# Block 0 projected first, the sample's rows behind it in column groups, and the sample's normalisation moved into a value phase

## What was changed

Order of the row groups: `ORDER` becomes block 0, 1, 2, 3, then the sample. Both the sample's rows and block 0's are turned before the first projection matmul. Block 0 is projected while the weights land. Behind it, the sample is projected by 64 matmuls of 8 rows, four at a time on four column groups of TensorE, into banks 5 and 6. ACT copies the result to a staging tile, SP stores it to DRAM (`raw_dram`). In the value phase of block 0, when 40 value rows have been used, SP loads it again, with `w_k`, into seven places that then no longer serve the gathers of that phase (19 places before row 40, 12 after); DVE and ACT do the sample's normalisation there, and TensorE its two small pieces at value positions 64 and 72. In the last value phase the turn of the sample's expert numbers moves from position 110 to 101, `S_U` from 112 to 110, `S_V` from 120 to 119.

```diff
+SAMPLE_PLACES, SAMPLE_PLACES_END = [160, 164, 176, 180, 64, 68, 72], 40
-S_U, S_V = 112, 120
+EXPERTS_S_AT, S_U, S_V = 101, 110, 119
...
-        ORDER = [SBLK] + list(range(NB))
+        ORDER = list(range(NB)) + [SBLK]
+        XROWS = [BD] + [P] * NB
+
+        def projected(t, i, w=512):
+
+            if t == NB:
+                return raw[0:BD, 512 * i:512 * i + w]
+            return ps[0:P, i, 0:w]
...
+            if q == P + SAMPLE_PLACES_END:
+                queue = [e for e in queue if e[0] not in SAMPLE_PLACES]
...
+            sp.wait_ge(raw_out, 128)
+            sp.wait_ge(top_done, 2)
+            sp.wait_ge(v_used, SAMPLE_PLACES_END)
+            sp.dma_start(raw[0:BD, :], raw_dram).then_inc(raw_in, 16)
+            sp.dma_start(wkS, w_k).then_inc(raw_in, 16)
+            store_rows(NB)
...
+            def stage_sample():
+                act.wait_ge(s_proj, 1)
+                for j in range(4):
+                    rows = slice(32 * j, 32 * j + BD)
+                    nc.scalar.activation(stage[rows, 0:512], ps[rows, 5, :], ACT.Copy)
+                    last = nc.scalar.activation(stage[rows, 512:512 + TAIL // 4], ps[rows, 6, 0:TAIL // 4], ACT.Copy)
+                last.then_inc(s_staged, 1)
...
             top_experts(1)
             open_gates(1)
+            tail_and_keys(NB)
+            queries_and_keys(NB)
...
             turn_x(0)
-            pe.wait_ge(xnT_done, 1)
-            for c in range(DC):
+            turn_x(1)
+            pe.wait_ge(xnT_done, 2)
+            for c in range(DC - 2):
                 pe.wait_ge(win_in[c], 16)
                 for i in PROJ_ORDER:
                     project_in(0, i, c)
...
+            for c in range(DC):
+                for j in range(4):
+                    T_.matmul(ps[32 * j:32 * j + BD, 5, :], xsT[:, BD * c:BD * c + BD], win[:, c, 512 * j:512 * j + 512],
+                              start=(c == 0), stop=(c == DC - 1), tile_position=(0, 32 * j), skip_group_check=True)
+                w = TAIL // 4
+                for j in range(4):
+                    last = T_.matmul(ps[32 * j:32 * j + BD, 6, 0:w], xsT[:, BD * c:BD * c + BD],
+                                     win[:, c, 2048 + w * j:2048 + w * j + w], start=(c == 0), stop=(c == DC - 1),
+                                     tile_position=(0, 32 * j), skip_group_check=True)
+            last.then_inc(s_proj, 1)
             turn_latents_in(0)
...
+            for t in (1, 2):
                 pe.wait_ge(fv_done, t)
                 for c in range(DC):
                     project_in(t, 3, c)
                 pe.wait_ge(tail_read, t)
                 for c in range(DC):
                     project_in(t, 2, c)
-                turn_heads(t - 2, range(0, 4))
+                if t == 1:
+                    sum_decays(0)
+                    pe.wait_ge(const2_in, 16 * 4)
+                    pe.wait_ge(s_staged, 1)
+                    expand_latents(0)
+                else:
+                    turn_heads(t - 1, range(0, 4))
                 for c in range(DC):
                     project_in(t, 4, c)
-                turn_heads(t - 2, range(4, 8))
+                if t == 2:
+                    turn_heads(t - 1, range(4, 8))
                 pe.wait_ge(head_read, t)
                 for c in range(DC):
                     project_in(t, 0, c)
-                heads_turned(t - 2)
-                turn_x(t + 1)
+                if t == 1:
+                    turn_heads(0, range(8))
+                heads_turned(t - 1)
+                turn_x(t + 2)
...
-            v_phase(0)
+            v_phase(0, {64: lambda: turn_latents_in(NB), 72: lambda: expand_latents(NB)})
...
-                      S_U - 2: turn_experts_s}
+                      EXPERTS_S_AT: turn_experts_s}
```

More of the change, by code:

```diff
@@ L128, in build @@
         x_first = part(48, D)
-        Vs = part(66, 512)
-        sq = [part(72, 2048)] * NB + [part(157.25, 2048)]
+        stage = part(64, 512 + TAIL // 4)
+        sq = [part(72, 2048)] * (NB - 1) + [part(157.25, 2048), part(64, 2048)]
+        raw = part(160, WIN)
+        wkS = part(72, 512)
+        pe9s = [pe9] * NB + [part(169.75, 288).rearrange("p (h d) -> p h d", h=9)]
+        rp9s = [rp9] * NB + [part(170.875, 288).rearrange("p (h d) -> p h d", h=9)]
+        rts = [rt] * NB + [part(172, 288).rearrange("p (i h d) -> p i h d", i=2, h=9)]
+        Qks = [Qk] * NB + [part(173.25, QW)]
+        Kks = [Kk] * NB + [part(178.375, QW)]
         wo_ch = [part(80 + 4 * c, D) if c < 4 else part(128 + 4 * (c - 4), D) for c in range(DC)]
@@ L195, in build @@
         QKB = [7, 5, 6, 7, 5, 6, 7, 5]
-        KVB = [5, 5, 5, 5, 2]
+        KVB = [5, 5, 5, 2, 5]
         OPB = [5, 6, 6, 6]
@@ L236, in build @@
         mrep = sb("mrep", [P, 256])
+        xsT = sb("xsT", [P, DC * BD])
         ptab = sb("ptab", [1, BD * NPG], I32)
@@ L283, in build @@
         proj_ps = sem("proj_ps")
+        raw_out = wo_late_in
+        raw_in = const_in
         sq_done = sem("sq_done")
@@ L360, in build @@
         s_sum = sem("s_sum")
+        s_staged = s_sum
         s_op = sem("s_op")
@@ L365, in build @@
         s_q = sem("s_q")
+        s_proj = s_q
         s_qr = sem("s_qr")
@@ L488, in store_rows @@
                 if b == SBLK:
-                    sp.dma_start(qs_dram, Qk[0:n, :]).then_inc(s_rows, 16)
-                    sp.dma_start(ks_dram, Kk[0:n, :]).then_inc(s_rows, 16)
-                    sp.dma_start(vs_dram, Vs[0:n, :]).then_inc(s_rows, 16)
+                    sp.dma_start(qs_dram, Qks[t][0:n, :]).then_inc(s_rows, 16)
+                    sp.dma_start(ks_dram, Kks[t][0:n, :]).then_inc(s_rows, 16)
+                    sp.dma_start(vs_dram, projected(t, 3)).then_inc(s_rows, 16)
                     sp.dma_start(cs_dram, ckvn[0:n, :]).then_inc(s_rows, 16)
             load_x(2)
+            sp.wait_ge(s_staged, 1)
+            for j in range(4):
+                sp.dma_start(raw_dram[:, 512 * j:512 * j + 512], stage[32 * j:32 * j + BD, 0:512]).then_inc(raw_out, 16)
+                w = TAIL // 4
+                sp.dma_start(raw_dram[:, 2048 + w * j:2048 + w * j + w],
+                             stage[32 * j:32 * j + BD, 512:512 + w]).then_inc(raw_out, 16)
+            load_x(3)
             store_rows(0)
-            load_x(3)
+            load_x(4)
             store_rows(1)
-            load_x(4)
             store_rows(2)
-            store_rows(3)
             def load_wq_quarter(i):
@@ L522, in _ @@
             load_wq_quarter(3)
-            store_rows(4)
+            store_rows(NB - 1)
             sp.wait_ge(sc_ps, 4)
@@ L633, in free_place @@
                 elif before == "queries_s":
-                    pool.wait_ge(s_q, 1)
+                    pool.wait_ge(s_q, 2)
                 else:
@@ L718, in x_squares @@
             def x_squares(t):
-                m = ROWS[ORDER[t]]
+                m = XROWS[t]
                 if t == 1:
@@ L724, in x_squares @@
                     act.wait_ge(x_in, 16 * max(t, 1))
-                if t > 1:
-                    act.wait_ge(proj_ps, 5 * (t - 1))
-                nc.scalar.activation(xn_flat[t % 2][0:m, :], x_of[t][0:m, :], ACT.Square,
+                if t > 2:
+                    act.wait_ge(proj_ps, 5 * (t - 2))
+                junk = part(64, D) if t == 2 else xn_flat[t % 2]
+                nc.scalar.activation(junk[0:m, :], x_of[t][0:m, :], ACT.Square,
                                      accum_out=ssa[0:m, 0:1]).then_inc(sumsq, 1)
@@ L733, in tail_group_norms @@
                 n = ROWS[b]
[L734 to L740, removed]
+                if b < NB:
+                    act.wait_ge(proj_ps, 5 * t + (5 if t == NB - 1 else 1))
+                    nc.scalar.activation(V[0:n, b, 512:1024], projected(t, 3), ACT.Copy).then_inc(fv_done, 1)
+                    act.wait_ge(proj_ps, 5 * t + (5 if t == NB - 1 else 2))
+                else:
+                    act.wait_ge(raw_in, 48 + 32)
+                nc.scalar.activation(sq[t][0:n, 1024:1536], projected(t, 2), ACT.Square)
+                if b < NB:
+                    act.wait_ge(proj_ps, 5 * t + (5 if t == NB - 1 else 3))
+                nc.scalar.activation(sq[t][0:n, 1536:1952], projected(t, 4, 416), ACT.Square).then_inc(sq_done, 1)
                 rms(n, 34, 16)
@@ L748, in query_squares @@
                 for i in range(2):
-                    act.wait_ge(proj_ps, 5 * t + 4 + i)
-                    nc.scalar.activation(sq[t][0:n, 512 * i:512 * i + 512], ps[0:n, i, :], ACT.Square)
+                    if t < NB:
+                        act.wait_ge(proj_ps, 5 * t + 4 + i)
+                    nc.scalar.activation(sq[t][0:n, 512 * i:512 * i + 512], projected(t, i), ACT.Square)
             def copy_latents(t):
@@ L759, in copy_rotated @@
                 act.wait_ge(rp_done, t + 1)
[L760 to L763, removed]
+                q3 = Qks[t][0:n, 0:H * KM].rearrange("p (h d) -> p h d", h=H)
```

(139 more changed lines are left out.)

56 lines of the change are left out of this document (30 added, 26 removed).

## The program it belongs to

```python
proj = jnp.einsum('btd,de->bte', rmsnorm(x, g_attn), w_in)          # 1024 -> 2472 columns
q_nope, q_pe, ckv, kpe, fq, fk, fv, f_logit = split(proj)           # each normalised, the pe parts rotated
kv = jnp.einsum('bsr,re->bse', ckv_all, w_ukv)                      # latents expanded to keys and values
x = x + W_o[groupnorm(mla_heads) | groupnorm(fox_heads)]            # causal attention; the sample reads its cache
# PEER: per token 8 heads x 16 experts out of 16384, chosen by product keys
u = peer_u[expert]                                                   # 128 rows of 1024 per token
act = gelu(einsum('thkd,td->thk', u, xb))
y = einsum('thk,thkd->td', gate * act, peer_v[expert])
```

## The kernel as it stood

| what | value |
|---|---|
| time, median of 3 runs | 2242.89 us (2238.61 to 2243.33) |
| the profiled execution: its own time, its span | 2242.21 us, 2240.4 us |
| mean granted TensorE clock, share of full speed | 0.856 |
| PE busy | 1682.7 us (75%) |
| DVE, ACT, POOL busy | 1121.7 us (50%), 384.0 us (17%), 1218.3 us (54%) |
| bytes read from HBM | 775.80 MB, 349 GB/s over the span |

### One profiled run, no edit

How to read it: one execution, slowest core, us unless ns; L and a number is a source line. 1 busy time by engine, 2 the same in 40 slices (tenths; PEclk the granted TensorE clock), 3 DMA queues, 4 the chain that set the end, 5 groups by cost and what they waited for, 6 DMA issues and landing times.

```text
span 2240.4 us, 31659 instructions
## 1 busy us (share of the span) xinstructions
PE 1682.7 (75%) x11199; PEld 707.8 (32%) x11199; DVE 1121.7 (50%) x2717; ACT 384.0 (17%) x812; POOL 1218.3 (54%) x1076
## 2 busy tenths in 40 slices
PE   8999888795789687789999777787666323236896
PEld 2455766440113343433334333331111000001221
DVE  2544798889305776391006676771000455552272
ACT  1222253311001122311213222310000000000110
POOL 0000074667777688466668787666233544454765
PEclk9999997888999888899999888899788655557997
DMA  5005395899999999999999999999999999999998
GB/s 230 23 21 181 118 372 205 313 408 407 393 409 378 381 377 399 379 353 395 399 399 391 397 399 399 399 367 391 402 401 401 409 404 404 404 405 393 410 385 310
DMA packets 258554, 784.77 MB, mean 350 GB/s; under 512 B 36593, under 2 KB 45450, under 8 KB 254938
## 3 DMA queue, kind: packets, MB, share of 16 engines
q0 software_dynamic: 150784, 547.43, 62.8%
q1 hardware_dynamic: 106442, 231.08, 27.6%
q10 hardware_dynamic: 1168, 4.23, 0.5%
HBM read 775.80 MB, written 6.81 MB: 349 GB/s over the span
## 4 chain that ended last, share of the span: by engine, by line
DMA 36%; PE 27%; POOL 16%; issue 7%; DVE 7%; SPq 7%; ACT 1%; DVEq 0%; POOLq 0%; ACTq 0%
POOL arena L650 15%; DMA arena<-peer_v,idxT 15%; DMA arena<-peer_u,eidx 14%; PE ps L1726 7%; PE ps L2039 6%; DMA arena<-vn_pool 5%; DVE arena L1488 3%; PE ps L2101 3%; PE ps L1966 2%; SPq L564 2%; SPq L567 2%; SPq L562 2%; PE ps L1955 1%; POOL arena L661 1%; PE ps L1841 1%
## 5 line engine op out<-in xcount | busy, mean ns | idle before, releaser
L650 POOL DMA_INDIRECT arena<-peer_u,eidx x512 | 642.9, 1256 | 626.7 <-PE ps L1955 275.1
L1488 DVE CUSTOM_DVE_ANT_0 arena<-arena 128x1024 f32<-128x1024 f32 x512 | 619.6, 1223 | 679.2 <-DMA arena<-peer_u,eidx 676.9
L650 POOL DMA_INDIRECT arena<-peer_v,idxT x512 | 521.6, 1019 | 359.8 <-PE ps L2039 252.6
L2039 PE MATMUL ps<-arena 128*32 128x512 f32 x2048 | 545.6, 638 | 100.7 <-DMA arena<-peer_v,idxT 97.8
L2101 PE MATMUL ps<-arena 128*128 128x512 f32 x512 | 291.0, 696 | 79.5 <-DMA arena<-kpe_pool 77.5
L2170 PE MATMUL ps<-arena 128*32 128x512 f32 x512 | 105.5, 895 | 264.3 <-DMA arena<-vn_pool 263.9
L990 ACT ACTIVATE arena<-ps 128x512 f32<-128x512 f32 x256 | 152.8, 597 | 519.8 <-PE ps L2101 519.7
L2039 PEld LDWEIGHTS ps<-arena 128*32 128x32 f32 x2048 | 104.1, 113 | 414.6 <-DMA arena<-peer_v,idxT 334.3
L1726 PE MATMUL ps<-arena 128*128 128x512 f32 (+3 forms) x400 | 172.7, 586 | 0.8 <-DMA arena<-w_in 0.8
L2101 PEld LDWEIGHTS ps<-arena 128*128 128x128 f32 x512 | 95.7, 207 | 204.0 <-issue 115.6
L2170 PEld LDWEIGHTS ps<-arena 128*32 128x32 f32 x512 | 13.3, 128 | 295.0 <-DMA arena<-vn_pool 148.2
(11 more groups left out here) (316 smaller groups left out, 1529.4 us busy)
## 6 DMA issues: line engine op xcount, KB each, us to landing
arena<-kt_pool SPq DMA_DIRECT2D x256, 320.0 KB
arena<-vn_pool SPq DMA_DIRECT2D x256, 320.0 KB
arena<-w_q SPq DMA_DIRECT2D x16, 1024.0 KB, 20.8
arena<-w_in SPq DMA_DIRECT2D x8, 1236.0 KB, 11.5
arena<-w_o SPq DMA_DIRECT2D x16, 512.0 KB, 10.6
arena<-w_q SPq DMA_DIRECT2D x4, 2048.0 KB, 11.0
arena<-peer_u,eidx POOLq DMA_INDIRECT x512
arena<-peer_v,idxT POOLq DMA_INDIRECT x512, 9.4
```

Of the source, the lines that this page charges most:

```text
L650: pool.indirect_dma_start(place[PLACE[q]], None, table, bass.IndirectOffsetOnAxis(ap=index, axis=0)).then_inc(g[SIGNAL[q]], 16)
L1488: V_.tensor_tensor_reduce(rows, rows, x, 1.0, 0.0, ALU.mult, ALU.add, acc[:, k:k + 1]).then_inc(u_used, 1)
L2039: return T_.matmul(ps[32 * j:32 * j + 32, i, :], W32[:, j, c, :], place[PLACE[q]][:, 512 * i:512 * i + 512], start=(c == 0), stop=(c == 31 ...
```

## Forecast, written ahead of the run

The prediction took TensorE to set the pace at the front and DMA to limit 540 to 692 us; 15 us at the front plus 5 us at the end made 20 us, so 2223 us, between 2212 and 2234.

## Timing with the edit

Faster: a run takes 0.6% less time than it did.

The changed kernel took 2227.34 us (median of 5 runs, 2223.47 to 2238.87) against 2243.33 us before (5 runs, 2238.61 to 2246.54). The ratio is 0.994, with a 95% interval of 0.9922 to 0.9958: 13.5 us less by the ratio, between 9.4 and 17.5, and 16.0 us less by the medians. A second series gave 0.9926 (0.9906 to 0.9946), 16.6 us less.

The account below looks back on a forecast made before the run.

Parts of the forecast that it names:

- TensorE sets the pace at the front, and the phases behind move up whole: Front, 10.8 to 48.3 us: TensorE busy throughout for the sample's 8 rows; everything up to the first gathers hangs on this.
- The sample's slot of 37.5 us is freed, and the sample costs 11 us in column groups: Front: block 0 takes the sample's slot; 64 full passes cost about 8.4 us, 64 narrow ones 2.5, leaving 26.5 us.
- 4 us for a later start and 7 us for new waits in block 1: Front: allowances for turning block 0's rows first and for its expansion, norms and head turns inside block 1; net 15 us.
- What is gained at the front stays gained: Behind the front: the phases after the first gathers move up whole, so the net 15 us counts in full.
- The moved normalisation costs almost nothing: Value phase, 540 to 692 us: DMA is the limit at share 1.02, DVE busy 39.8 of 152 us; twelve places suffice.
- the strongest way to the other side: Late reload of parked rows stalls TensorE at positions 64 and 72, places run dry: about 2252 us; chance of slower 0.06.
- Most of POOL's stand of 8.65 us goes, but queued transfers absorb part: 5 us: End: turning the sample's expert numbers nine positions earlier removes most of POOL's stand; queued transfers absorb part, 5 us counted.

## Review

### Why the prediction was right, and where a term was off

The forecast was 2223 us with a range of 2212 to 2234; 2227.34 us was measured. The main cause of the outcome is two gains of about equal size that add. The front of TensorE's work became shorter, so that the first gather was issued 10.4 us earlier: the changed kernel with the three positions of the last value phase put back took 2235.5 us, 6.1 us less than before (2.7 to 9.2). And the earlier turn of the sample's expert numbers took away POOL's stand of 8.65 us near the end: the kernel before with only those positions changed took 2235.73 us, 7.4 us less (4.3 to 10.3). Together that is 13.5 us, and the whole change measured 13.5 us in one series and 16.6 us (12.1 to 21.1) in the one in which the parts were timed.

**TensorE sets the pace at the front, and the phases behind move up whole.** Right. With the sample's projection done three times, the first gather came 17.7 us later and the median rose by 19.3 us: within the noise, a microsecond spent at the front is one at the end.

**The sample's slot of 37.5 us is freed, and the sample costs 11 us in column groups.** Right in kind; its stage took 8.6 us, of which eight chunks of 1.04 us make 8.3. The wide passes cost 6.9 us and the narrow ones 1.4 us, where the forecast had 8.4 and 2.5: it read 0.13 us for a wide pass from a stretch in which other matmuls ran in between, and here a wide pass took 0.11 us.

**4 us for a later start and 7 us for new waits in block 1.** This is the step that failed, by size: what came off the freed slot was 18.5 us, not 11, of which 5.65 us were the start, 2.65 us block 0's own stage, which the forecast had put at nothing, and 10.2 us block 1. The start was 5.65 us later (16.48 in place of 10.83 us). Block 0's stage grew by 2.65 us (39.85 against 37.20 us, 48.30 to 85.50, in the profile before), though its expansion was no longer in it. The reason was a wait that the forecast did not have: PE had to turn block 1's rows after the fourth chunk, and these rows, asked for at 15.75 us, landed behind the weights at 35.30 us; PE stood for 3.79 us. Before, the same rows were asked for at 14.76 us but turned only at about 76 us, so that they had the sample's whole slot to land in. With that turn moved two chunks on, the wait was gone and the first gather came 3.7 us earlier still. Block 1's stage took 49.96 us against 39.80 us for a steady block: 4.7 us of waits, about 2 us for the expansion of block 0, and 2.6 us because 16 passes that take 7.03 us at full clock took 9.62 us. These passes stood behind the longest of the waits (3.21 us), and the granted clock was 0.50 from 103.2 to 106.0 us and 0.59 from there to 109.0 us. The rest, under 1 us, was not traced. The forecast had the waits and the expansion in its 7 us, and they came to about that, but it had nothing for the clock. So the sum is 37.5 - 8.6 - 18.5 = 10.4 us, not 15.

**What is gained at the front stays gained.** Not wholly by the ratio, by which 10.4 us at the first gather were 6.1 us at the end (2.7 to 9.2). By the medians of the same runs they were 9.8 us, and the profile of one kernel differs from that of another by several us even where the two run the same: the kernel with only the end changed was between 8.0 us ahead of the kernel before and 3.1 us behind it in the gathers ahead of the last phase. So the size of the loss is not settled. One place where lead is lost was found, near the end of block 0's dots. There the second profile of the changed kernel, which was 11.3 us ahead at dot 112, was 5.6 us ahead at the seventh value gather. Behind the 0.8 us in which DVE finishes the gates (the normalised weights of the chosen experts), its dots run without a pause, and three gathers take 1.6 to 2.0 us in place of 0.95 to issue. With the gates finished at dot 126 these gathers took about 1.0 us, and the lead went from 11.5 us at the first gather to 9.2 us at value gather 120, where the changed kernel's second profile went from 10.5 to 5.4; a gain in time was not shown (2224.4 us, within the intervals of the changed kernel). Four profiles of kernels with the changed front and the gates at dot 112 show all three slow gathers. The fifth, with block 1's rows turned two chunks later, shows one of 1.60 us there, and so does the kernel before; the one with only the end changed shows none above 1.24 us. As far as the diff shows, nothing that the engines run between the front and this place is changed, so it is the timing that differs: with only the end changed, the dot behind the gates waited 0.79 us for its data, and with the rows turned later the third dot behind them waited 0.40 us. Why the data came later there was not tried, and that is left open.

**The moved normalisation costs almost nothing.** Right. The parked rows were asked for at 580.5 us and the first instruction that used them began at 587.2 us; TensorE's piece at position 64 came at 612.6 us, when its input had been ready for 21 us:

```profile
580.53 0.30 SPq L580 DMA_DIRECT2D arena<-raw_scratch  x1
...
587.22 0.63 ACT L780 ACTIVATE arena<-arena 8x512 f32<-8x512 f32 x1 [6.00 <-DMA arena<-w_k]
...
591.36 0.34 DVE L1235 SCALAR_TENSOR_TENSOR ckvn<-arena,rv,gs 8x128 f32<-8x128 f32 x1
...
612.65 0.22 PE L1811 MATMUL ps<-con,ckvn 8*128 8x8 f32 x1
```

The DMA share of the value phase stayed at 1.02, and the lead changed by 0.3 us or less between value gathers 12 and 120 in both profiles of the changed kernel. So the strongest way to the other side, a late reload that lets the reduced places run dry, did not come about.

**Most of POOL's stand of 8.65 us goes, but queued transfers absorb part: 5 us.** The mechanism was right, the term too small: 7.4 us reached the end (4.3 to 10.3). The turn at position 101 came 3 us behind the gates, and POOL went on without a stand (0.31 us).

That the forecast came within 5 us of the measured time is in part luck: against the 20 us of its sum it had 5 us too much at the front and, by the ratio, some 4 us that were lost behind it, and 2 us too little at the end made up for a part. The single profile was misleading at first, since it showed none of the front's gain at the first value gather. It was the slowest of five executions and had TensorE at half its clock, 1.2 GHz, for some 36 us in block 1's attention; the same kernel profiled again had 12 us of it, as before the change, and kept its lead there.

### What to carry to other kernels

Rows of few tokens that use TensorE's columns badly are worth projecting in column groups, behind a full block that then takes over the wait for the weights; but look at what each row group's own load lands behind, since the slot that goes also was the time in which the next rows arrived. A position in a mixed phase at which an index is turned should be set by when its input is ready, not by where it is used: here the turn stood 14.4 us behind its input and could come nine positions earlier, 3.0 us behind it, and its reader never stood. And where two parts of a change act at two ends of a kernel, run each alone: one profile of the whole put all of the gain to the end, and two timed runs showed that they share it.

### What the runs showed of the hardware

Executions of one kernel differ in how long TensorE is held at half clock in the same stage. In block 1's attention, four profiles of kernels with the changed front (the changed kernel's second, the one with the old end, the one with the later gates, and the one with the sample projected three times) show about 10 to 15 us near half clock; two others (the changed kernel's first, and the one with block 1's rows turned later) show 36 to 38 us. In the changed kernel's first profile PE was busy for 2.96 of the 4 us in which the clock fell, and for nearly all of the time while it stayed low. The long stretch cost 8.4 and 9.5 us of lead, and both executions were the slowest of their kernel, 2238.87 and 2238.79 us. What decides between the two lengths was not found.

Near the end of block 0's dots a gather took POOL 0.94 to 0.98 us where DVE paused between its dots and 1.6 to 2.0 us where the dots ran back to back. The same holds over the whole second profile of the changed kernel: 233 of the 255 gathers that took more than 1.3 us had dots beside them for at least three tenths of their time, and most of the other 22 had other DVE operations on two tensors beside them. The Trainium skill, "SBUF — State Buffer", section "Who interferes with whom", states that a DVE instruction with two SBUF inputs contends with a GpSimd instruction that reads SBUF. The traces here agree with it as far as they go: the dots have two inputs in the arena, which lies in SBUF, the gather reads its expert numbers from SBUF, and its time doubled beside dots without a pause.

Four column groups ran four at a time: eight passes of 512 columns took 0.86 us from their start to that of the narrow passes, and passes of 512 columns that run one after the other take 0.43 us each (16 in 6.87 us from start to start).
